# Reciprocal roots by ScalarE and VectorE instead of GpSimd's power, and the order of the banks in which x is turned

## The chip, the cores and the metric

The kernel runs on one NeuronCore of a Trainium2 chip. The metric is the device time of the whole program in microseconds (us). The core has a matrix engine (TensorE, "PE" in the rows; its weight loads are "PEld"), an elementwise engine (VectorE, "DVE"), an engine for activation functions (ScalarE, "ACT"), a general engine (GpSimd, "POOL") and SyncE ("SP"), which here only issues DMA transfers. Each engine runs its own stream of instructions in order; they are kept in step by semaphores, counters that one engine raises and another waits for. SBUF is the on-chip memory of 128 partitions; PSUM is the memory into which TensorE writes its results.

## The reference

A two-layer encoder on 1024 tokens of width 1024. Per layer: one combined projection of the normed x; differential attention, latent attention (MLA) and multi-scale pooling on its parts; an output projection; and a mixture of experts. The change touches only the first stage, the projection and its norms:

```python
def _rms_norm(x, g):
    xf = x.astype(jnp.float32)
    y = xf * lax.rsqrt(jnp.mean(xf * xf, axis=-1, keepdims=True) + RMS_EPS)
    return (y * g.astype(jnp.float32)).astype(x.dtype)
...
        h = _rms_norm(x, norm1_g[l])
        proj = h @ w_in[l]
        dq, dk, dv, cq, ckv, kr, pu = jnp.split(proj, IN_SPLITS, axis=-1)
        dq = _rms_norm(dq.reshape(b, s, DIFF_HEADS, 2, DIFF_QK_DIM), diff_q_norm_g[l])
        dk = _rms_norm(dk.reshape(b, s, DIFF_HEADS, 2, DIFF_QK_DIM), diff_k_norm_g[l])
...
        q = (_rms_norm(cq, mla_q_lat_norm_g[l]) @ mla_w_uq[l]).reshape(b, s, MLA_HEADS, MLA_NOPE_DIM + MLA_ROPE_DIM)
        kv = (_rms_norm(ckv, mla_kv_lat_norm_g[l]) @ mla_w_ukv[l]).reshape(b, s, MLA_HEADS, MLA_NOPE_DIM + MLA_V_DIM)
        q_nope = _rms_norm(q[..., :MLA_NOPE_DIM], mla_q_nope_norm_g[l])
        q_rope = _rotate(_rms_norm(q[..., MLA_NOPE_DIM:], mla_q_rope_norm_g[l]),
                         cos[None, :, None, :], sin[None, :, None, :])
        k_nope = _rms_norm(kv[..., :MLA_NOPE_DIM], mla_k_nope_norm_g[l])
        k_rope = _rotate(_rms_norm(kr, mla_k_rope_norm_g[l]), cos[None], sin[None])
```

So each token's row of the projection needs 19 reciprocal roots (16 for the heads of the differential queries and keys, one each for the two latents and the rotary key), and each row of the MLA queries and keys 12 more.

## The kernel before

A layer has three phases, with a barrier over all engines between them: phase 1 projects and norms, phase 2 is attention, pooling, output projection and routing, phase 3 the experts. Within a phase the order of the work on each engine is written out by hand; waits count semaphores, and a table at the top of the file holds how often each count is used in a layer (`USES`) and in a step of a loop (`LOOP_USES`).

Phase 1 walks over eight tiles of 128 tokens. The normed x of a tile (`xn1`) is turned on TensorE by eight transposes of 128x128 (`turn_x`, L688), four into each of the PSUM banks PA and PB; ScalarE copies PA, VectorE copies PB, into one of two buffers `hT1`. The projection has five chunks of columns (`project`, L695), each in its own PSUM bank of PS; ScalarE copies them into `pj` and `V` (L1065). TensorE's order in the body for tile i is: projection chunk 0; the turning of the normed differential queries and keys of tile i-1 (`turn_maps`, L716, which waits for `pj_normed`); chunk 4; the turning of the pooling input and the latents (`turn_rest`, L723 to L728); chunk 3; the MLA query product (`up_q`, L733, L734); chunk 1; the MLA key and value product (`up_kv`, L739); the turning of x of tile i+1 (`turn_x`); chunk 2; and the turning of the MLA queries and keys of tile i-1 (`turn_mla`, L746, which waits for `mla_normed`). The bodies for tiles 1 to 6 are a loop of three steps of two; tile 7 stands behind it, without `turn_x`, and then the rest of its work alone.

VectorE's order per body: keys out of PB (L1263); x of tile i+1 combined (L1306) and normed (L1314, L1317); the pooling input and the MLA products out of PB (L1261); its half of the turned x (L1261); `norm_mla` for tile i-1 (L1364 to L1388); `measure_projected` for tile i (the means of squares, L1338 to L1343); the MLA keys out of PB (`keep_mla`, L1263); `norm_projected` for tile i (L1347 to L1358). The squares of the projection (`square_projected`, L1331) are taken inside `norm_mla`, between asking for its reciprocal roots and waiting for them. `settle` is a wait of VectorE for its own last instruction.

A reciprocal root is computed so: VectorE writes mean square plus epsilon into `st[:, 1]` and raises `var_ready`; GpSimd raises it to the power -0.5 (L1736) into `st[:, 2]` and raises `rstd_ready`; VectorE waits for that. In phase 1 this happens three times a tile: 1 column for x, 12 for the MLA heads, 19 for the projection.

At the stage's end SyncE, once all chunks are copied, loads what phase 2 needs (ALiBi bias, window counts, `w_out`; L1855, L1906, L1907). ScalarE stores each tile's queries to DRAM (L1085), and waits for the store before it writes the next ones into the same buffer.

Of the kernel before, what the change touches and what calls it, by code (L numbers as in the profile page):

```python
# [27 lines left out]
ALU = mybir.AluOpType  # L28
ACT = mybir.ActivationFunctionType
# [6 lines left out]
NT = SEQ // P  # L36
# [26 lines left out]
EPS = 1e-6  # L63
# [46 lines left out]
class Counts:  # L110
# [22 lines left out]
    def loop(self, eng, key, first, end, by=1):  # L133
# [9 lines left out]
        for k, c in self.all.items():  # L143
            used = c.k + c.per_step * first - start[k]
            if used:
# [58 lines left out]
         'yf': 24,  # L204
         'small': 1},
 'dve': {'phase': 20,
         'step': 441,
         'tb': 144,
         'mine': 144,
         'xsq': 16,  # L210
         'rstd': 40,
         'kept': 40,
# [18 lines left out]
         'out': 16,  # L231
         'small': 1,
         'wr': 1,
         'lgf': 8,
         'lgk': 8},
 'pool': {'phase': 20,
          'step': 13,
          'var': 40,
          'inv': 4,
# [52 lines left out]
               'yb': 6}},  # L292
 'act': {'p1': {'ta': 8, 'mine': 8, 'x': 2, 'pf': 10, 'qst': 2},
         'p2': {'ta': 22, 'mine': 22, 'biased': 16, 'max': 8, 'xup': 4},
         'p3': {'ta': 6, 'mine': 6, 'guf': 6, 'dn': 6, 'yf': 6}},
 'dve': {'p1': {'step': 52,
                'tb': 12,
                'mine': 12,
                'xsq': 2,
                'rstd': 6,  # L300
                'kept': 10,
                'x': 2},
         'p2': {'step': 30,
# [20 lines left out]
                'yf': 6}},  # L324
 'pool': {'p1': {'var': 6},
          'p2': {'var': 2},
# [12 lines left out]
def program(nc, x, w_in, w_uq, w_ukv, pool_w, w_out, w_router, w_gate, w_up, w_down,  # L339
# [8 lines left out]
    with ctx, nc.allow_low_precision(reason="whole numbers below 2**24 become indices"):  # L348
# [137 lines left out]
        def expert_in(t, band):  # L486
# [7 lines left out]
            "phase_done", "carried", "consts_loaded", "small_ready", "lam_exp", "lam_sum", "step_dve", "step_pool",  # L494
            "win_loaded0", "x_loaded", "gain_loaded", "x_squared", "var_ready", "rstd_ready", "xn_ready",
            "ta_full", "ta_free", "tb_full", "tb_free", "proj_full", "proj_kept", "pj_normed", "mla_normed",
# [161 lines left out]
        def _(pe):  # L658
# [24 lines left out]
            def turn_x():  # L683
                pe.wait_ge(s.xn_ready, xn.next())
                for c, bank, full, k0 in ((tb, PB, s.tb_full, 4), (ta, PA, s.ta_full, 0)):
                    pe.wait_ge(c.sem, c.next())
                    for k in range(4):
                        t = pe.transpose(bank[:, k * P:(k + 1) * P], xn1[:, (k0 + k) * P:(k0 + k + 1) * P], ident)  # L688
                    t.then_inc(full, 1)
# [344 lines left out]
        def _(act):  # L1034
# [8 lines left out]
            yfree = n.on(s.y_free, "yf")  # L1043
            small_r = n.on(s.small_ready, "small")

            def scaled(out_, in_, scale):
# [3 lines left out]
            def square_x():  # L1050
                act.wait_ge(s.x_combined, xl.next())
                act.activation(xn1, xt1, ACT.Square, accum_out=st[:, 0, 20:21]).then_inc(s.x_squared, 1)

            def keep_x(odd):
# [33 lines left out]
            def phase1():  # L1088
# [6 lines left out]
                keep_projected(0, ORDER)  # L1095
                keep_x(1)

                def body(i, odd, last):
# [7 lines left out]
                    if not last:  # L1106
                        keep_x(1 - odd)
                    keep_projected(i, ORDER[4:])
                    keep_mla(i - 1)
                with n.loop(act, "p1", 0, NT // 2 - 1) as j:  # L1110
                    body(j * 2 + 1, 1, False)
                    body(j * 2 + 2, 0, False)
                body(T, 1, True)
                keep_queries()
                keep_latents()
                keep_mla(T)
                act.wait_ge(s.q_stored, qst.last())
# [115 lines left out]
        def _(dve):  # L1233
# [12 lines left out]
            outf = n.on(s.out_full, "out")  # L1246
            smr = n.on(s.small_ready, "small")
            wrl, lgf, lgk = n.on(s.wr_loaded, "wr", 32), n.on(s.logits_full, "lgf"), n.on(s.logits_kept, "lgk")

# [20 lines left out]
            def over(a, m):  # L1270
                return a.unsqueeze(1).broadcast_to([a.shape[0], m, a.shape[1]])

            def rsqrt_asked(t):
# [59 lines left out]
            def measure_projected():  # L1333
# [8 lines left out]
                settle()  # L1342
                dve.tensor_scalar(st[:, 1, 0:NSTAT], st[:, 0, 0:NSTAT], EPS, None, ALU.add).then_inc(s.var_ready, 1)  # L1343

            def norm_projected(i):

                dve.wait_ge(s.rstd_ready, rstd.next())  # L1347
                v = pj[:, 0:O_LAT].rearrange("p (g d) -> p g d", g=16)
# [12 lines left out]
            def norm_mla(i, final=False):  # L1361
# [13 lines left out]
                settle()  # L1375
                dve.tensor_scalar(st[:, 1, 0:12], st[:, 0, 0:12], EPS, None, ALU.add).then_inc(s.var_ready, 1)
                if not final:
                    square_projected()
                dve.wait_ge(s.rstd_ready, rstd.next())
                do(dve.tensor_tensor(qc[:, :, 0:NOPE], q[:, :, 0:NOPE], bc(st[:, 2, 0:4], NOPE), ALU.mult))  # L1380
# [345 lines left out]
        def _(pool):  # L1726
# [35 lines left out]
            def phase1():  # L1762
                rsqrt(20, 1)
                rsqrt(20, 1)
                rsqrt(0, NSTAT)

                def body(last):
                    if not last:
                        rsqrt(20, 1)
                    rsqrt(0, 12)  # L1770
                    rsqrt(0, NSTAT)
                with n.loop(pool, "p1", 0, NT // 2 - 1):
                    body(False)
                    body(False)
                body(True)
                rsqrt(0, 12)

# [372 lines left out]
```

## Time and profile before

| | us |
|---|---|
| median of 3 runs | 2302.78 (2299.72 to 2304.72) |
| the profiled execution | 2300.53 |
| its span | 2298.7 |
| TensorE busy | 2016.4 (88%) |
| VectorE busy | 1113.5 (48%) |
| ScalarE busy | 526.0 (23%) |
| GpSimd busy | 323.2 (14%) |

The span is the time from the first to the last instruction in the trace of the profiled execution. Phase 1 takes 12.5 to 353 us in layer 0 and 1133 to 1483 in layer 1 (from ScalarE's first table load to its last store of queries in the timeline). An engine's busy time holds its instructions alone; its waits are in the list of waits, and what ended a wait stands in brackets behind an instruction in the timeline.

### The profile page before, as it was taken

What the parts mean: (1) busy time and instruction counts of PE and PEld (TensorE: products, weight loads), DVE (VectorE), ACT (ScalarE), POOL (GpSimd) and SP (SyncE); (2) the same over time, 40 slices, a digit from 0 to 9 for tenths busy, and PEclk for the clock granted to TensorE, in tenths of its full rate; (3) what the DMA queues carried; (4) which work ended last, traced back from release to release, by engine and by line L of the source; (5) the groups of instructions that cost most, each with busy time, mean ns of one, the idle gap of its engine ahead of it and who ended that gap; (6) DMA issues with size and microseconds to landing.
All of it is one profiled execution on the core that took longest, in us unless ns stands there. A gap on an engine that the chain in (4) does not pass through costs nothing.

```text
span 2298.7 us, 34310 instructions
## 1 busy us (share of the span) xinstructions
PE 2016.4 (88%) x12264; PEld 1065.6 (46%) x12264; DVE 1113.5 (48%) x2181; ACT 526.0 (23%) x970; POOL 323.2 (14%) x207
## 2 busy tenths in 40 slices
PE   6989877999999879999498989589999996999991
PEld 3545434666556533333154545256666664333330
DVE  3444436666666542332134444476666665333323
ACT  1111112444343311111011111133444341111110
POOL 0111116000000011121002111340000000111110
PEclk9999977999999989999799999699999998999996
DMA  6101031211111379999721110403211115899995
GB/s 234 46 28 55 27 128 56 92 56 66 62 55 55 156 294 399 393 406 365 263 95 50 75 58 37 156 19 110 70 58 55 63 38 221 334 397 397 387 362 235
DMA packets 90970, 370.83 MB, mean 161 GB/s; under 512 B 14320, under 2 KB 15472, under 8 KB 72432
## 3 DMA queue, kind: packets, MB, share of 16 engines
q1 hardware_dynamic: 72432, 314.49, 36.0%
q0 software_dynamic: 13824, 33.58, 3.8%
q10 hardware_dynamic: 4608, 21.37, 2.3%
q8 instruction: 64, 1.05, 0.2%
q14 instruction: 42, 0.34, 0.0%
HBM read 323.25 MB, written 62.91 MB: 168 GB/s over the span
## 4 chain that ended last, share of the span: by engine, by line
issue 63%; PE 19%; DMA 8%; POOL 7%; DVE 2%; POOLq 1%; SPq 0%; ACT 0%; PEldq 0%; DVEq 0%; ACTq 0%
PE PS L967 11%; DMA work<-h_dram,work 6%; PE PS L983 5%; POOL st L1736 5%; DMA work<-y_dram 1%; POOL wreg L1758 1%; POOL wreg L1747 1%; PE PA L956 1%; POOL put L1759 1%; PE PB L956 1%; DVE work L1653 0%; POOLq L532 0%; DMA y_dram<-work 0%; PE PS L990 0%; DMA q_dram<-work 0%
## 5 line engine op out<-in xcount | busy, mean ns | idle before, releaser
L1736 POOL TENSOR_TENSOR st<-st,cst 128x4 f32<-128x4 f32 (+3 forms) x80 | 149.8, 1873 | 1373.9 <-DVE st L1473 493.7
L967 PE MATMUL PS<-wreg,work 128*32 128x512 f32 x1920 | 284.0, 597 | 0.0
L1261 DVE COPY work<-PB 128x512 f32<-128x512 f32 (+1 forms) x232 | 157.5, 679 | 234.4 <-PE PB L739 107.4
L695 PE MATMUL PS<-wreg 128*128 128x512 f32 (+2 forms) x640 | 241.2, 530 | 2.2 <-ACT wreg L1056 2.2
L876 PE MATMUL PS<-wreg,work 128*128 128x512 f32 x512 | 227.5, 598 | 0.7
L967 PE MATMUL PS<-qreg,work 128*32 128x512 f32 x1152 | 226.0, 594 | 0.0
L1445 DVE CUSTOM_DVE_ANT_0 work<-PS,wreg 128x1024 f32<-128x1024 f32 x128 | 152.6, 1220 | 99.6 <-PE PS L802 97.9
L1124 ACT ACTIVATE work<-work,mn 128x1024 f32<-128x1024 f32 x128 | 146.8, 1147 | 201.5 <-DVE mn L1445 199.7
L695 PE MATMUL PS<-wreg,work 128*128 128x512 f32 (+2 forms) x480 | 184.0, 537 | 0.0
L695 PEld LDWEIGHTS PS<-wreg 128*128 128x128 f32 x640 | 119.8, 192 | 105.2 <-issue 90.4
L967 PEld LDWEIGHTS PS<-wreg,work 128*32 128x32 f32 x1920 | 75.1, 110 | 174.1 <-issue 169.5
L876 PEld LDWEIGHTS PS<-wreg,work 128*128 128x128 f32 x512 | 94.8, 190 | 122.0 <-issue 118.7
L1674 DVE TENSOR_TENSOR work<-work,PS 128x256 f32<-128x256 f32 x48 | 20.2, 421 | 269.9 <-ACT work L1194 269.9
L983 PE MATMUL PS<-wreg,work 128*32 128x512 f32 x960 | 144.4, 592 | 0.0
L824 PEld LDWEIGHTS PS<-qreg,work 128*128 128x128 f32 x1024 | 120.6, 192 | 42.2 <-issue 40.9
L824 PE MATMUL PS<-qreg,work 128*128 128x128 f32 x1024 | 128.7, 279 | 6.2 <-ACT work L1133 6.2
L695 PEld LDWEIGHTS PS<-wreg,work 128*128 128x128 f32 x480 | 91.3, 196 | 78.2 <-issue 67.1
L983 PE MATMUL PS<-qreg,work 128*32 128x512 f32 x576 | 115.4, 592 | 1.6 <-DVE work L1680 1.6
L651 POOL DMA_INDIRECT y_dram<-work x48 | 48.2, 1005 | 459.2 <-DVE work L1653 252.1
L1128 ACT ACTIVATE work<-PS,mn 128x1024 f32<-128x1024 f32 x64 | 71.4, 1115 | 162.2 <-DVE mn L1448 162.2
L1133 ACT COPY work<-PA 128x512 f32<-128x512 f32 x144 | 83.0, 576 | 64.0 <-PE PA L815 43.3
L1653 DVE COPY work<-PS 128x512 f32<-128x512 f32 x48 | 33.2, 692 | 127.0 <-PE PS L983 127.0
(194 smaller groups left out, 2714.1 us busy)
## 6 DMA issues: line engine op xcount, KB each, us to landing
wreg<-in_w_gate SPq DMA_DIRECT2D x40, 1024.0 KB, 7.6
wreg<-in_w_up SPq DMA_DIRECT2D x40, 1024.0 KB, 11.5
wreg<-in_w_down SPq DMA_DIRECT2D x40, 1024.0 KB, 12.9
qreg<-in_w_gate SPq DMA_DIRECT2D x24, 1024.0 KB, 11.1
qreg<-in_w_up SPq DMA_DIRECT2D x24, 1024.0 KB, 13.8
qreg<-in_w_down SPq DMA_DIRECT2D x24, 1024.0 KB, 13.0
out<-work SPq DMA_DIRECT2D x32, 512.0 KB, 2.6
wreg<-in_alibi SPq DMA_DIRECT2D x16, 1024.0 KB, 5.5
```

Source lines behind the costliest of these rows:

```text
L651: return pool.indirect_dma_start(out=y_dram[:, :], out_offset=bass.IndirectOffsetOnAxis(ap=eids[0:n, q, 1:2], axis=0), in_=Y[0:n, r, :], i ...
L695: t = pe.matmul(PS[:, c * HALF:c * HALF + w], hT1[odd][:, k, :], win[:, k, c0:c0 + w], start=(k == 0), stop=(k == KD - 1))
L824: t = pe.matmul(OD[:, u, :], AT[0][:, k, :], V[:, k, u * DV:(u + 1) * DV], start=(k == 0), stop=(k == NT - 1))
L876: t = pe.matmul(OUT[half], catT[:, k, :], wo[:, k, half * HALF:(half + 1) * HALF], start=(k == 0), stop=(k == 5))
L967: m = pe.matmul(GU[rows, :].rearrange("p (m n) -> p m n", m=2), gT[r][:, k, rows], gate_up_of(home(expert_in(t, b), g))[:, :, k, :], start ...
L983: m = pe.matmul(DN[rows, ns], hT[:, f, rows], down_of(home(expert_in(t, b), g))[:, f, ns], start=(f == 0), stop=(f == 1))
L1124: act.activation(E[:, m % 4, :], SC[:, m % 2, :], ACT.Exp, scale=-1.0, bias=mn[:, m:m + 1], accum_out=rs[:, m:m + 1]).then_inc(s.exp_done, 1)
L1128: act.activation(E[:, m % 4, :], S[m % 2], ACT.Exp, bias=mn[:, m:m + 1], accum_out=rs[:, m:m + 1]).then_inc(s.exp_done, 1)
L1133: act.copy(dst[:, 0:4, :], PA[:, :].rearrange("p (k t) -> p k t", k=4)).then_inc(s.ta_free, 1)
L1261: t = dve.tensor_copy(dst, src)
L1445: dve.tensor_tensor_reduce(SC[:, m % 2, :], S[m % 2], bias[:, u, :], 1.0, 3.0e38, ALU.add, ALU.min, mn[:, m:m + 1]).then_inc(s.biased, 1)
L1736: pool.tensor_tensor(st[:, 2, c0:c0 + w], st[:, 1, c0:c0 + w], cst[:, K_NH:K_NH + w], ALU.pow).then_inc(s.rstd_ready, 1)
```

## The change

Three things are changed, all in phase 1. The 12 and the 19 reciprocal roots are computed without GpSimd: ScalarE takes the square root of `st[:, 1]` into `st[:, 2]`, VectorE takes its reciprocal and corrects it by one Newton step (three further instructions, each waiting for the one before). ScalarE's roots stand before its copy of chunk 2, and behind its store of the queries. GpSimd keeps the one column for x. And `turn_x` turns the first half of x into PA first and the second half into PB, where PB came first before.

```diff
@@ -290,16 +292,17 @@
- 'act': {'p1': {'ta': 8, 'mine': 8, 'x': 2, 'pf': 10, 'qst': 2},
+ 'act': {'p1': {'ta': 8, 'mine': 8, 'x': 2, 'pf': 10, 'qst': 2, 'ms': 4},
...
@@ -682,7 +685,7 @@
             def turn_x():
                 pe.wait_ge(s.xn_ready, xn.next())
-                for c, bank, full, k0 in ((tb, PB, s.tb_full, 4), (ta, PA, s.ta_full, 0)):
+                for c, bank, full, k0 in ((ta, PA, s.ta_full, 0), (tb, PB, s.tb_full, 4)):
                     pe.wait_ge(c.sem, c.next())
...
@@ -1050,6 +1054,10 @@
+
+            def roots(w):
+                act.wait_ge(s.ms_ready, msr.next())
+                act.activation(st[:, 2, 0:w], st[:, 1, 0:w], ACT.Sqrt).then_inc(s.root_ready, 1)
...
@@ -1094,6 +1102,7 @@
                 square_x()
                 keep_projected(0, ORDER)
                 keep_x(1)
+                roots(NSTAT)
...
@@ -1105,14 +1114,17 @@
                     keep_projected(i, ORDER[1:4])
                     if not last:
                         keep_x(1 - odd)
+                    roots(12)
                     keep_projected(i, ORDER[4:])
                     keep_mla(i - 1)
+                    roots(NSTAT)
...
                 body(T, 1, True)
                 keep_queries()
                 keep_latents()
+                roots(12)
                 keep_mla(T)
...
@@ -1269,6 +1282,18 @@
+            def invert_roots(w):
+                dve.wait_ge(s.root_ready, rootr.next())
+                t, v, r = st[:, 0, 0:w], st[:, 1, 0:w], st[:, 2, 0:w]
+                do(dve.reciprocal(r, r))
+                settle()
+                do(dve.scalar_tensor_tensor(t, v, -0.5, r, ALU.mult, ALU.mult))
+                settle()
+                do(dve.tensor_tensor(t, t, r, ALU.mult))
+                settle()
+                do(dve.scalar_tensor_tensor(r, t, 1.5, r, ALU.add, ALU.mult))
+                settle()
...
@@ -1340,11 +1365,11 @@
-                dve.tensor_scalar(st[:, 1, 0:NSTAT], st[:, 0, 0:NSTAT], EPS, None, ALU.add).then_inc(s.var_ready, 1)
+                dve.tensor_scalar(st[:, 1, 0:NSTAT], st[:, 0, 0:NSTAT], EPS, None, ALU.add).then_inc(s.ms_ready, 1)
 
             def norm_projected(i):
 
-                dve.wait_ge(s.rstd_ready, rstd.next())
+                invert_roots(NSTAT)
...
@@ -1373,10 +1398,10 @@
-                dve.tensor_scalar(st[:, 1, 0:12], st[:, 0, 0:12], EPS, None, ALU.add).then_inc(s.var_ready, 1)
+                dve.tensor_scalar(st[:, 1, 0:12], st[:, 0, 0:12], EPS, None, ALU.add).then_inc(s.ms_ready, 1)
                 if not final:
                     square_projected()
-                dve.wait_ge(s.rstd_ready, rstd.next())
+                invert_roots(12)
...
@@ -1762,18 +1787,8 @@
             def phase1():
                 rsqrt(20, 1)
                 rsqrt(20, 1)
-                rsqrt(0, NSTAT)
-
-                def body(last):
-                    if not last:
-                        rsqrt(20, 1)
-                    rsqrt(0, 12)
-                    rsqrt(0, NSTAT)
-                with n.loop(pool, "p1", 0, NT // 2 - 1):
-                    body(False)
-                    body(False)
-                body(True)
-                rsqrt(0, 12)
+                with n.loop(pool, "p1", 0, NT - 2):
+                    rsqrt(20, 1)
```

On VectorE, in `norm_mla` in the loop's first body, these instructions stood before (`work` holds the MLA products and their squares, `st` the statistics; ISA and REGISTER_ALU rows belong to waits; x4x64 and the like are shapes):

```order
L1374 TENSOR_TENSOR st<-st,cst 128x12
L1256 REGISTER_ALU
L1376 TENSOR_SCALAR st<-st 128x12
L1329 ISA
L1331 TENSOR_TENSOR work<-work 128x1376
L1379 REGISTER_ALU
L1380 TENSOR_TENSOR work<-work,st 128x4x64
```

and these stand there now:

```order
L1354 ISA
L1356 TENSOR_TENSOR work<-work 128x1376
L1287 ISA
L1289 RECIPROCAL st<-st 128x12
L1269 REGISTER_ALU
L1291 SCALAR_TENSOR_TENSOR st<-st 128x12
L1269 REGISTER_ALU
L1293 TENSOR_TENSOR st<-st 128x12
L1269 REGISTER_ALU
L1295 SCALAR_TENSOR_TENSOR st<-st 128x12
L1269 REGISTER_ALU
L1405 TENSOR_TENSOR work<-work,st 128x4x64
```

Between the squares of the projection and the scaling of the MLA queries there is no wait for GpSimd any more but one for ScalarE, and four small instructions, each with its wait for the last.

On ScalarE, in the loop's first body, after the copy of the turned x (the COPY from PA), there stood before the copy of chunk 2 into `qreg`, the scaling of the turned MLA queries and the store of the queries:

```order
L1056 COPY work<-PA 128x512
L1061 REGISTER_ALU
L1065 ISA
L1065 COPY qreg<-PS 128x512
L1082 REGISTER_ALU
L1047 ACTIVATE work<-PA,der 96x512
L1084 REGISTER_ALU
L1085 ISA
L1085 DMA q_dram<-work 128x1024
```

and now, directly behind the same copy (L1064), the roots stand before the copy of chunk 2 and behind the store:

```order
L1059 ISA
L1060 ACTIVATE st<-st 128x12
L1069 REGISTER_ALU
L1073 ISA
L1073 COPY qreg<-PS 128x512
L1090 REGISTER_ALU
L1051 ACTIVATE work<-PA,der 96x512
L1092 REGISTER_ALU
L1093 ISA
L1093 DMA q_dram<-work 128x1024
L1059 REGISTER_ALU
L1060 ACTIVATE st<-st 128x19
```

The root and the exponent need different function tables. ScalarE's stream has a table load for the root once, ahead of the loop, and one for the exponent at the start of phase 2; no load stands in the loop. The first place, before the loop:

```order
L1064 COPY wreg<-PA 128x512
L1059 ISA
L1060 ACT_TABLE_LOAD
L1060 ACTIVATE st<-st 128x19
L135 UNCONDITIONAL_BRANCH
```

The load stands between the copy of the turned x and the first root; the second is in front of the first exponent, behind the barrier.

## Rows read from the trace of the kernel before

**Rows 1.** The page's strip of TensorE's granted clock, in tenths, 40 slices.

```profile
PEclk9999977999999989999799999699999998999996
```

**Rows 2.** Waits of TensorE, 60 to 322 us: total, times, longest.

```profile
PE PA L746 <- DVE work L1388: 12.4, 6, 2.2
PE PB L688 <- DVE work L1261: 4.7, 6, 0.8
PE PA L716 <- DVE work L1358: 3.2, 4, 2.0
```

**Rows 3.** TensorE's windows: length, busy, clock, DMA; and waits, 390 to 810.

```profile
170.00:180.00 10.00, 9.67 (x26) 0.83 0.13 52
...
PE PS L837 <- DVE work L1261: 12.3, 8, 1.6
```

**Rows 4.** Timeline, 120 to 185 us: start, duration, instruction, idle before it.

```profile
121.75 0.66 PE L688 MATMUL PB<-cst,work 128*128 128x128 f32 x4 [0.79 <-DVE work L1261]
...
122.25 0.60 PE L688 MATMUL PA<-cst,work 128*128 128x128 f32 x4
...
122.68 7.03 PE L695 MATMUL PS<-wreg,work 128*128 128x512 f32 x16
...
125.68 0.17 DVE L1376 TENSOR_SCALAR st<-st 128x12 f32<-128x12 f32 x1
...
125.78 1.59 DVE L1331 TENSOR_TENSOR work<-work 128x1376 f32<-128x1376 f32 x1
125.94 3.57 POOL L1736 TENSOR_TENSOR st<-st,cst 128x12 f32<-128x12 f32 x1 [17.58 <-DVE st L1376]
...
129.54 0.42 DVE L1380 TENSOR_TENSOR work<-work,st 128x256 f32<-128x256 f32 x1 [2.17 <-POOL st L1736]
...
131.95 0.64 PE L746 MATMUL PA<-cst,work 128*96 128x128 f32 x4 [2.23 <-DVE work L1388]
...
133.86 0.75 DVE L1263 TENSOR_SCALAR qreg<-PB,cur 96x512 f32 x1
133.99 3.37 POOL L1736 TENSOR_TENSOR st<-st,cst 128x19 f32<-128x19 f32 x1 [4.49 <-DVE st L1343]
...
137.40 1.23 DVE L1349 TENSOR_TENSOR work<-work,st 128x1024 f32<-128x1024 f32 x1 [2.79 <-POOL st L1736]
...
140.30 0.65 PE L716 MATMUL PA<-cst,work 128*128 128x128 f32 x4 [0.41 <-DVE work L1358]
...
171.36 8.60 PE L695 MATMUL PS<-wreg,work 128*128 128x512 f32 x16
```

**Rows 5.** Timeline: small instructions of ScalarE and VectorE elsewhere.

```profile
19.95 0.20 ACT L1092 ACTIVATE der<-der 128x2 f32<-128x2 f32 x1
...
367.62 0.16 DVE L1454 RECIPROCAL rc<-rs 128x2 f32<-128x2 f32 x1
...
367.82 0.27 DVE L1456 TENSOR_SCALAR cf<-rs,rc,der 128x1 f32<-128x1 f32 x1
```

**Rows 6.** Timeline of ScalarE at two places, and waits, 60 to 330.

```profile
12.52 1.28 ACT L1052 ACT_TABLE_LOAD   x1 [12.52 <-issue]
...
361.31 1.15 ACT L1124 ACTIVATE work<-work,mn 128x1024 f32<-128x1024 f32 x1 [8.33 <-DVE mn L1445]
...
ACT work L1047 <- PE PA L716: 60.1, 7, 10.4
...
POOL st L1736 <- DVE st L1314: 55.9, 6, 10.1
```

**Rows 7.** Timeline at the loop's entry and the stage's end, layer 0.

```profile
59.60 1.22 DVE L1349 TENSOR_TENSOR work<-work,st 128x1024 f32<-128x1024 f32 x1 [3.50 <-POOL st L1736]
...
332.29 1.11 PE L716 MATMUL PA<-cst,work 128*128 128x128 f32 x4 [6.77 <-DVE work L1358]
...
333.70 0.69 ACT L1047 ACTIVATE work<-PA,der 128x512 f32<-128x512 f32 x1 [8.23 <-DMA q_dram<-work]
...
349.24 0.42 DVE L1380 TENSOR_TENSOR work<-work,st 128x256 f32<-128x256 f32 x1 [2.38 <-POOL st L1736]
```

More of the change, by code:

```diff
@@ L204 @@
          'yf': 24,
-         'small': 1},
+         'small': 1,
+         'ms': 16},
  'dve': {'phase': 20,
-         'step': 441,
+         'step': 505,
          'tb': 144,
@@ L210 @@
          'xsq': 16,
-         'rstd': 40,
+         'rstd': 24,
          'kept': 40,
@@ L232 @@
          'small': 1,
+         'root': 16,
          'wr': 1,
@@ L237 @@
           'step': 13,
-          'var': 40,
+          'var': 24,
           'inv': 4,
@@ L292 @@
                'yb': 6}},
- 'act': {'p1': {'ta': 8, 'mine': 8, 'x': 2, 'pf': 10, 'qst': 2},
+ 'act': {'p1': {'ta': 8, 'mine': 8, 'x': 2, 'pf': 10, 'qst': 2, 'ms': 4},
          'p2': {'ta': 22, 'mine': 22, 'biased': 16, 'max': 8, 'xup': 4},
          'p3': {'ta': 6, 'mine': 6, 'guf': 6, 'dn': 6, 'yf': 6}},
- 'dve': {'p1': {'step': 52,
+ 'dve': {'p1': {'step': 68,
                 'tb': 12,
@@ L299 @@
                 'xsq': 2,
-                'rstd': 6,
+                'rstd': 2,
                 'kept': 10,
-                'x': 2},
+                'x': 2,
+                'root': 4},
          'p2': {'step': 30,
@@ L324 @@
                 'yf': 6}},
- 'pool': {'p1': {'var': 6},
+ 'pool': {'p1': {'var': 1},
           'p2': {'var': 2},
@@ L494, in program @@
             "phase_done", "carried", "consts_loaded", "small_ready", "lam_exp", "lam_sum", "step_dve", "step_pool",
-            "win_loaded0", "x_loaded", "gain_loaded", "x_squared", "var_ready", "rstd_ready", "xn_ready",
+            "win_loaded0", "x_loaded", "gain_loaded", "x_squared", "var_ready", "rstd_ready", "ms_ready", "root_ready", "xn_ready",
             "ta_full", "ta_free", "tb_full", "tb_free", "proj_full", "proj_kept", "pj_normed", "mla_normed",
@@ L1044, in _ @@
             small_r = n.on(s.small_ready, "small")
+            msr = n.on(s.ms_ready, "ms")
             def scaled(out_, in_, scale):
@@ L1247, in _ @@
             smr = n.on(s.small_ready, "small")
+            rootr = n.on(s.root_ready, "root")
             wrl, lgf, lgk = n.on(s.wr_loaded, "wr", 32), n.on(s.logits_full, "lgf"), n.on(s.logits_kept, "lgk")
```

## The prediction

> **What bounds the kernel now.** I read the page first. TensorE is the busiest engine, and the strip of its granted clock is mostly 9 with some lower digits [rows 1]. So I asked of the projection stage, the only one that the change touches: where does TensorE wait, and where is its clock low? The list of waits over the loop of layer 0 (60 to 322 us) has three lines [rows 2]: six waits of at most 2.2 us, 12.4 us in all, before the turning of the MLA queries and keys (PA, L746), which wait for VectorE's L1388; six of 0.8 us, 4.7 in all, before the turning of x (PB, L688), which wait for VectorE's copy out of PB; and four, 3.2 in all, before the turning of the normed projection (L716), which wait for L1358. The same list over layer 1's loop has the same lines to 0.1 us. The last of the four is the loop's entry (2.0 us); the other three are 0.4 each.
>
> The timeline of one tile shows what these waits are made of [rows 4]. The variance of the MLA heads is ready at 125.85 (L1376: 125.68 and 0.17). GpSimd's power starts at 125.94 and takes 3.57; VectorE does the next squares beside it (L1331, 125.78 and 1.59, so to 127.37), then stands idle 2.17 and goes on at 129.54 (L1380). Its chain ends in L1388, and TensorE, which had finished its projection at 129.71 (122.68 and 7.03), waits 2.23, to 131.95. So GpSimd's power is on the path. The second power of a tile (133.99, 3.37 us) holds VectorE until 137.40 (idle 2.79), and TensorE feels 0.41 of it at 140.30. Thus one tile is bound by VectorE's chain from the last MLA product (L739) to L746, and for the rest by TensorE.
>
> The granted clock gives a second term. In 10-us windows it is 1.00 nearly throughout the loop, but 0.83 in three windows of each layer, one of them 170 to 180 [rows 3]. There the projection behind the wait takes 8.60 us where its neighbour takes 7.03 [rows 4]: half clock (1.2 GHz for 2.4), which costs 1.6. All three spells of a layer's loop begin at an L746 just after its wait. In phase 2, in contrast, the granted clock is 1.00 over 390 to 800 us though TensorE waits 1.6 us before L837 once a tile [rows 3].
>
> **The change, part by part.** Swapping the banks: x goes first into PA, which is free, and only its second half waits for PB. PB is freed at the same time as before, so VectorE's copy of it does not move, nor does the chain behind it. TensorE starts the last projection 0.43 to 0.50 earlier (the pitch from L688's PB to PA is 122.25 less 121.75), which it then waits away at L746. Taken alone this is worth 0 in the loop. At the stage's entry it costs: PB is now turned last, VectorE copies it 0.4 to 0.5 later, and its squares of tile 0 start that much later.
>
> The root on ScalarE: its nearest row is the Exp on 128x2, 0.20 us [rows 5]; I take 0.22 for 19 columns and 0.03 for each handover. In front of the power of the MLA heads ScalarE is idle (it stands at its wait for the last projection), so the root is ready at about 126.15, well inside VectorE's squares. After the projection's variance (133.9) ScalarE has just sent its q tile; VectorE copies out of PB until 134.61 (L1263, 133.86 and 0.75), which covers the root too.
>
> The four new VectorE instructions: each depends on the one before. Dependent small ones start 0.20 apart (reciprocal L1454 at 367.62, L1456 behind it at 367.82) [rows 5]. An instruction with two pointer scalars, L1456, takes 0.27, and 0.31 would be the pitch after it. I take 0.21, so 0.84 for four; at 0.31 it is 1.24. The lower end is 0.17 each, 0.68, their bare duration (L1376).
> - MLA heads: VectorE is free at 127.29 (the next instruction starts some 0.08 before the modelled end), and goes on at 127.29 + 0.84 + 0.02 = 128.15 for 129.54: 1.39 us earlier.
> - Projection: 134.53 + 0.84 + 0.03 = 135.40 for 137.40: 2.0 earlier.
>
> At L746 TensorE gains 1.39 in each of 7 tiles. At L716 pj is ready 3.4 earlier than before, more than the 0.41 that TensorE waited, so this wait goes; what is late next there is TensorE itself. At the loop's entry VectorE asked for the power, stood idle 3.50 us from 56.10, and began L1349 at 59.60 [rows 7]; the new chain begins it at 56.10 + 0.28 + 0.84 = 57.22, 2.38 earlier, less 0.5 for the swap: 1.87, nearly all of the 2.0 wait. Per layer:
> - entry 1.9; L746 7 x 1.39 = 9.7; L716 in the three tiles with a wait 1.2.
> - Half clock: after the change TensorE ends the projection at 129.25 and L746 starts at 130.56: a wait of 1.3 us. That is below the 1.6 at L837, of which phase 2 of layer 0 has eight without a fall, and well below the 2.0 to 2.2 behind which the clock fell in half of the tiles. I take all three spells as gone: 3 x 1.57 plus the little that they hid = 5.0.
> - The stage's end: TensorE waits 6.77 for pj (332.29) and then ScalarE waits for the store of q, until 333.70 [rows 7]. That store queues behind the load of the ALiBi bias and its followers, which the last projection sets off and which do not move; the store itself is issued 1.39 earlier. If it landed no earlier, nothing more than some 1.2 of the 3.4 would show; if it comes ahead of part of the loads, all does. So 0 to 2.0 beyond the 1.39 already counted; I take 1.7.
> - The last tile's power stands alone: VectorE idles 2.38 before 349.24. From L1376's end 0.28 + 0.84 replaces 2.39: 1.28.
>
> Sum 1.9 + 9.7 + 1.2 + 5.0 + 1.7 + 1.3 = 20.8 us, for two layers 41.6. The profiled execution took 2300.53 (span 2298.7), so 2258.9; it lies 2.2 below the median of the three runs. I predict **2260**.
>
> Moves that cost nothing as I read it: GpSimd keeps only x's power, before which it idled 9 us on average [rows 6]. ScalarE must now load the root's table once a layer and the exponent's again, 1.28 each [rows 6]: the first falls into its idleness of 10.4 us before the first queries are copied (the longest of the seven before L1047), the second before the first exponent of phase 2, where it idles 8.33. Were a cover gone, 1.3 each, 5.1 in all.
>
> The Trainium skill, "ScalarE: Activation LUTs", section "Table sets: the hidden batching unit", speaks against this change: exp and sqrt lie in different sets, and calls should be batched by set; by its section "What ACT_TABLE_LOAD costs" each switch is 1.28 and a drain of 1.38 us, 2.66 together. The load's 1.28 agrees with [rows 6]; the drain no row here shows. By the page the four switches would cost 10.6 us if nothing hid them; within 8.33 and 10 us of idleness they fit, so the sum is the same. The Trainium skill, "VectorE: DVE Perf Modes", section "First, the fixed hardware budget", says that reciprocal repeats its divide step 8 times; for 12 columns an estimate from that is 0.1 us more a call, some 1.6 us in all. The 128x2 row (0.16) is too narrow to show it.
>
> **The rivals.**
> 1. The spells of half clock stay (or begin behind 1.3-us waits). For: I can't say from the trace why three of six waits brought one. Against: L837. Then 10 us come back: 2269.
> 2. The small VectorE instructions are dearer than 0.21 (reciprocal on 19 columns, pointerless three-operand ones). At 0.31, 0.4 a call: about 10 calls a layer on the path, 8 us; with the stage's end at its lower bound (3.4) and a few spells: 2272 to 2280.
> 3. Slower: VectorE's four steps take the place of the power as the wait. The place is between L1331 and L1380; they replace 0.84 + 1.39 = 2.23 us, so the point is 0.56 us an instruction. At 0.65 each call loses 0.4, 16 calls 6 us, and the wait at L746 grows to 2.6, with a spell behind all instead of half, 10 us more: 2316. Against: every small row of VectorE is at 0.15 to 0.31.
> 4. Nothing shows, since another limit (x's loads, the queues) holds each tile. Against: those waits are absent from the list [rows 2]. 2300.
>
> **How the numbers follow.** Forecast 0.61, rival 1 0.20, rival 2 0.12, rival 3 0.04, rival 4 0.03. A difference under 0.2% (4.6 us) could not be told from none. All of the first three are faster: 0.93; same 0.03; slower 0.04. The forecast's own range is 2252 to 2267; with rivals 1 and 2, 2248 to 2276.
>
> **What would show it.** In the new trace: the wait before the turning of MLA queries 1.2 to 1.4 in each tile; none before the turning of pj in the loop; the wait for PB before x's second half about 0.3; no 10-us window of the loop below 1.00; VectorE's four new instructions 0.8 to 0.9 from first start to the next work; roots of 0.2 us with no wait of VectorE for them in the loop; the distance from one tile's L746 to the next 2.0 us less than that of a tile at full clock before. I am wrong if it shrinks by less than 1 us, if the root is late behind a copy or a table load, or if the fall of the clock stays.

## The result: 2263.7 us for 2301.3, and the profile after

| | before | after |
|---|---|---|
| median of 4 runs each, us | 2301.25 (2298.89 to 2304.72) | 2263.71 (2261.51 to 2266.57) |
| ratio | | 0.9832, 95% interval 0.9815 to 0.9850 |
| span of the profiled execution | 2298.7 | 2259.8 |
| TensorE busy | 2016.4 | 2001.3 |
| VectorE busy | 1113.5 | 1134.4 |
| GpSimd busy | 323.2 | 210.8 |

The change makes the kernel 37.5 us faster; 2260 was forecast, with 2252 to 2267 as the likeliest case's own range. The page's strip of the granted clock, which answers to [rows 1]:

```profile
PEclk9999978999999989999799999699999997999996
```

The slices of phase 1 are at 9 but for its end (the 7 and 8 in layer 0, the first 6 in layer 1). There TensorE waits for a good part of the time and runs at half clock, before the change as after it, so its rows of that stretch are longer than those of the loop (L719 1.11 us for 0.60). In 10-us windows (length, TensorE busy, clock, DMA share, GB/s) the loop of layer 0 is at 1.00 from 60 to 310 us; the stretch that answers to the window of [rows 3]:

```profile
170.00:180.00 10.00, 10.00 (x47) 1.00 0.17 59
```

Next the list of waits of TensorE over the loop of layer 0, now 60 to 305 us (total, times, longest), which answers to [rows 2]:

```profile
PE PA L749 <- DVE work L1413: 6.4, 6, 1.1
PE PB L691 <- DVE work L1274: 2.1, 6, 0.3
PE PA L719 <- DVE work L1383: 0.2, 1, 0.2
```

The wait before the turning of the MLA queries (L746 before, L749 now) has halved, 12.4 us to 6.4; that for PB went from 4.7 to 2.1; that for pj is gone but for 0.2 at the loop's entry. The timeline of one tile (start, duration, engine and line, shape, idle time before) answers to [rows 4]:

```profile
116.45 0.60 PE L691 MATMUL PA<-cst,work 128*128 128x128 f32 x4
...
117.40 0.66 PE L691 MATMUL PB<-cst,work 128*128 128x128 f32 x4 [0.35 <-DVE work L1274]
117.89 7.03 PE L698 MATMUL PS<-wreg,work 128*128 128x512 f32 x16
...
121.33 0.17 DVE L1401 TENSOR_SCALAR st<-st 128x12 f32<-128x12 f32 x1
121.43 1.59 DVE L1356 TENSOR_TENSOR work<-work 128x1376 f32<-128x1376 f32 x1
121.54 0.21 ACT L1060 ACTIVATE st<-st 128x12 f32<-128x12 f32 x1 [3.86 <-DVE st L1401]
122.94 0.22 DVE L1289 RECIPROCAL st<-st 128x12 f32<-128x12 f32 x1
123.19 0.17 DVE L1291 SCALAR_TENSOR_TENSOR st<-st 128x12 f32<-128x12 f32 x1
123.40 0.17 DVE L1293 TENSOR_TENSOR st<-st 128x12 f32<-128x12 f32 x1
123.61 0.17 DVE L1295 SCALAR_TENSOR_TENSOR st<-st 128x12 f32<-128x12 f32 x1
123.81 0.42 DVE L1405 TENSOR_TENSOR work<-work,st 128x256 f32<-128x256 f32 x1
...
125.93 0.64 PE L749 MATMUL PA<-cst,work 128*96 128x128 f32 x4 [1.01 <-DVE work L1413]
...
127.94 0.22 ACT L1060 ACTIVATE st<-st 128x19 f32<-128x19 f32 x1 [0.65 <-DVE st L1368]
128.51 0.26 DVE L1289 RECIPROCAL st<-st 128x19 f32<-128x19 f32 x1
...
129.45 1.23 DVE L1374 TENSOR_TENSOR work<-work,st 128x1024 f32<-128x1024 f32 x1
...
133.71 0.60 PE L719 MATMUL PA<-cst,work 128*128 128x128 f32 x4
```

The root is done at 121.75, long before VectorE has finished its squares; four small instructions of 0.20 to 0.25 pitch follow without idle time, and from the variance (L1401) to the scaling (L1405) it is 2.48 us where it was 3.86 (125.68 to 129.54 in [rows 4]). The distance from one tile's MLA turning to the next is 36.28 and 36.39 in turn, in all tiles of both loops; before it was 38.3 to 38.4, and 39.4 to 39.6 where the clock fell.

Where the time came from, by the starts of three instructions in both timelines (the turning of the first pj, of the last body's MLA heads, and of the last MLA heads):

| stretch, us | layer 0 | layer 1 | forecast per layer |
|---|---|---|---|
| start of the layer to the first pj | 1.3 | 2.2 | 1.9 |
| to the last body's MLA turning | 16.9 | 16.9 | 9.7 + 1.2 + 5.0 = 15.9 |
| to the last MLA turning | 1.4 | 1.7 | 1.7 + 1.3 = 3.0 |
| sum | 19.6 | 20.8 | 20.8 |

Phases 2 and 3 together are 1.5 us longer in this pair of profiles (layer 0 +4.3, layer 1 and the end -2.8), which makes up the 38.9 between the spans. Two short spells of half clock in phase 2 lay in layer 1 before and lie in layer 0 now. They are worth 3.0 us together, in the one layer for the worse and in the other for the better, and cancel: in the profiles of the two kernels and in a second one of the kernel before (`before_again`), phase 2, from its first matmul (L802, L805 now) to the first of phase 3 (L935, L938 now), takes 454.6 us without a spell (twice), 456.1 with one, 457.6 and 457.7 with two and 459.2 with three. The 1.5 us lie behind it, in phase 3 (1.3 in layer 0, 0.2 in layer 1 and the end); no run isolates their cause.

### The profile page after: what moved, and what is told of

It is laid out like the page before. It is cut to its first block, busy times and chain, and to the rows that moved or that the text cites. A ratio compares the mean times of both kernels' runs of the same rounds, so it can differ in the third digit from the quotient of the medians.

```text
span 2259.8 us, 34566 instructions
## 1 busy us (share of the span) xinstructions
PE 2001.3 (89%) x12264; PEld 1060.0 (47%) x12264; DVE 1134.4 (50%) x2309; ACT 537.7 (24%) x1006; POOL 210.8 (9%) x175
## 4 chain that ended last, share of the span: by engine, by line
issue 41%; PE 39%; DMA 9%; DVE 6%; POOL 4%; POOLq 1%; ACT 0%; SPq 0%; DVEq 0%; ACTq 0%
PE PS L698 13%; PE PS L970 11%; DMA work<-h_dram,work 6%; PE PS L986 6%; PE PS L708 3%; DMA work<-y_dram 1%; POOL wreg L1783 1%; POOL wreg L1772 1%; DMA q_dram<-work 1%; PE PA L959 1%; POOL put L1784 1%; DVE work L1274 1%; PE PB L959 1%; PE PB L742 1%; PE PB L737 1%
## 5 line engine op out<-in xcount | busy, mean ns | idle before, releaser
L698 PE MATMUL PS<-wreg,work 128*128 128x512 f32 (+2 forms) x480 | 178.3, 524 | 0.0
L1761 POOL TENSOR_TENSOR st<-st,cst 128x1 f32<-128x1 f32 (+1 forms) x48 | 40.4, 842 | 1282.5 <-DVE st L1339 496.5
L1206 ACT ACTIVATE work<-PS 128x256 f32<-128x256 f32 x48 | 18.4, 384 | 329.7 <-PE PS L970 329.7
```

Source lines behind the costliest of these rows:

```text
L698: t = pe.matmul(PS[:, c * HALF:c * HALF + w], hT1[odd][:, k, :], win[:, k, c0:c0 + w], start=(k == 0), stop=(k == KD - 1))
```

## The experiments

### The two halves of the change

`swap_only` is the kernel before with this edit; `roots_only` is the changed kernel without it:

```diff
             def turn_x():
                 pe.wait_ge(s.xn_ready, xn.next())
-                for c, bank, full, k0 in ((tb, PB, s.tb_full, 4), (ta, PA, s.ta_full, 0)):
+                for c, bank, full, k0 in ((ta, PA, s.ta_full, 0), (tb, PB, s.tb_full, 4)):
```

> The kernel before with x turned into PA first; the roots stay with GpSimd. If the swap is absorbed by the wait for the MLA chain: the wait before L746 grows from 2.06 to 2.5 us a tile, the distance from tile to tile at full clock stays 38.4 us, the loop's waits for PB shrink to 0.35, and the time is that of before, give or take 0.2%. If longer waits bring the fall of the clock more often, there are 4 to 6 spells of half clock a loop for 3, and up to 8 us are lost. Rival (the swap carries a real part of the change's 37 us): 5 us or more faster than before.

> The changed kernel with x turned into PB first, as before. If the whole gain is in the roots: the wait before the MLA turning is 0.6 us, the wait for PB 0.79, the distance from tile to tile 36.3 us, and the time is that of the changed kernel within 0.2%, if anything 0.5 us a layer less since tile 0's squares start earlier. Rival (swap matters): 5 us or more slower than the changed kernel.

Measured: `swap_only` 2302.52 for 2300.64, ratio 1.0000 (0.9990 to 1.0011, 10 runs against 13): no difference. `roots_only` 2262.56, ratio 0.9823 (0.9799 to 0.9846): the changed kernel's time. The waits of TensorE in the loop of layer 0, first `swap_only`:

```profile
PE PA L746 <- DVE work L1388: 15.0, 6, 2.7
PE PA L716 <- DVE work L1358: 3.5, 4, 2.4
PE PB L688 <- DVE work L1261: 2.1, 6, 0.3
```

and `roots_only`:

```profile
PE PB L691 <- DVE work L1274: 4.7, 6, 0.8
PE PA L749 <- DVE work L1413: 3.7, 6, 0.7
```

The swap takes 2.6 us of wait away at PB and 2.6 come back before the MLA turning (12.4 to 15.0): what TensorE saves it waits away 7 us later, since VectorE's chain has not moved. The longest wait of L716, at the loop's entry, is 2.4 for 2.0: that is the price of turning PB last where VectorE's squares wait for it.

### Each of the two roots alone

`mla_only` gives the projection's 19 roots back to GpSimd, `proj_only` the MLA heads' 12. The edit of `mla_only` (GpSimd's own loop gets `rsqrt(0, NSTAT)` back, ScalarE loses `roots(NSTAT)`); that of `proj_only` is the same for the 12 columns:

```diff
-                dve.tensor_scalar(st[:, 1, 0:NSTAT], st[:, 0, 0:NSTAT], EPS, None, ALU.add).then_inc(s.ms_ready, 1)
+                dve.tensor_scalar(st[:, 1, 0:NSTAT], st[:, 0, 0:NSTAT], EPS, None, ALU.add).then_inc(s.var_ready, 1)
...
-                invert_roots(NSTAT)
+                dve.wait_ge(s.rstd_ready, rstd.next())
```

> The changed kernel with the 19 roots of the projection given back to GpSimd; the 12 of the MLA heads stay on ScalarE and VectorE. My theory: no spells of half clock in the loop (wait before the MLA turning about 1.1), but the wait before the turning of pj is back at 0.4 a tile, in all tiles (some 0.5 with the lost overlap), and 1.5 to 2 us at the stage's end and 1 at the entry: 6 to 10 us slower than the changed kernel, 2270 to 2274. Rival (each of the two powers is worth half): 2282.

> The changed kernel with the 12 roots of the MLA heads given back to GpSimd; the 19 of the projection stay on ScalarE and VectorE. My theory: the wait before the MLA turning is 2.5 us again in each tile, the distance at full clock 37.8 us, the clock falls in half of the tiles or more, and the gain on before is 0.5 us a tile and 1 at the entry: 8 to 10 us, 2292, less up to 8 if every wait of 2.5 brings a spell. Rival (halves): 2282.

Measured: `mla_only` 2274.47, ratio 0.9881 (0.9862 to 0.9900); `proj_only` 2283.83, ratio 0.9926 (0.9909 to 0.9942). The MLA heads' roots alone bring 26 us, the projection's alone 17: more together than the change's 38. With either alone nearly all spells of half clock are gone from the loops (none and one), so that what they cost is counted in both. The waits of `mla_only` in the loop of layer 0:

```profile
PE PA L749 <- DVE work L1411: 6.3, 6, 1.1
PE PA L719 <- DVE work L1381: 4.8, 7, 2.4
```

and of `proj_only`:

```profile
PE PA L749 <- DVE work L1411: 14.6, 6, 2.5
```

`mla_only` came out 0.5 us above the top of what was expected: its tiles are 36.9 to 37.0 us long, 0.6 above the changed kernel where 0.4 to 0.5 was put down, and it is 10.8 us slower in the whole. `proj_only` missed: 2292 was expected, 2284 came. Its waits are as expected (2.4 to 2.5 us, tiles of 37.7), but only one of the twelve brought a spell of half clock. So the length of the wait may not be what decides, and the next experiments ask that.

### The wait made longer again: what does the clock follow?

`pad2`, `pad5` and `pad8` are the changed kernel with that many small instructions in the chain of the MLA heads; their result is thrown away:

```diff
                 invert_roots(12)
+                if not final:
+                    for _ in range(5):
+                        do(dve.tensor_tensor(st[:, 0, 0:12], st[:, 1, 0:12], st[:, 1, 0:12], ALU.mult))
+                        settle()
```

> The changed kernel with two more small dependent VectorE instructions behind the 12 roots of the MLA heads, in the seven tiles before the last (their result is thrown away). Each costs its pitch, 0.21 us, on the path: wait before the MLA turning 1.5 in place of 1.06, distance 36.75, 14 x 0.42 = 5.9 us slower than the changed kernel, 2269 to 2270. Clock: if the length of the wait decides, no spell of half clock in the loops. Rival (the small instructions are hidden): no change.

> The same with five: wait 2.1 us, as long as before the change; distance 37.4; 14 x 1.05 = 14.7 us slower than the changed kernel, 2278, without the clock. If the length of the wait decides on the clock, about six of the twelve waits in the loops bring a spell of half clock (1.6 us each, 10 us more: 2288). Rival (another thing decides, as the one spell behind twelve waits of 2.4 us in proj_only suggests): any other number; with none, 2278.

> The kernel with five small instructions more (pad5), unchanged, profiled once more: waits of 2.0 to 2.15 us again. If length alone decided, about half of the twelve would bring half clock; pad5's profile had one. A different number than one at the same waits would say that neither the length nor the program decides.

> Eight small instructions more: wait before the MLA turning 2.7 us, distance 38.0, 14 x 1.68 = 23.5 us slower than the changed kernel, 2287, plus 1.6 for each spell. If longer waits bring more spells, there are more than before's six in twelve: 2300 or so. If the length does not matter within this reach, zero to six: 2287 to 2297.

> The kernel before, unchanged, profiled once more. If something fixed in the program decides which of the waits of 2.0 to 2.2 us bring half clock, the same three tiles of each layer show it again. If it is a matter of how the waits fall in time, other tiles or another number do, and the rest of the loops is the same to 0.1 us.

Measured: `pad2` 2268.29 (ratio 0.9853, 0.9829 to 0.9877); `pad5` 2280.48 (0.9895, 0.9865 to 0.9925; its four runs go from 2270.5 to 2283.2); `pad5_again` 2277.6, `pad8` 2294.0 and `before_again` 2298.5, one run each. The tiles are longer than the changed kernel's by 0.40, 1.02 and 1.63 us, 0.20 for each small instruction: there is no cover for any of them. This bears out VectorE's chain as the bound, and the price at which the four new ones were taken.

A spell of half clock shows in a 10-us window (columns: length, TensorE busy, clock, DMA share, GB/s). `pad5_again` has its only one here; the tile around it takes 39.1 us, its neighbours 37.3 to 37.4:

```profile
190.00:200.00 10.00, 9.65 (x29) 1.00 0.00 0
...
200.00:210.00 10.00, 7.97 (x21) 0.83 0.13 52
```

The count over all profiles, twelve waits in the two loops of each (the last body, behind the loop, is not counted: TensorE runs out of projection there, and in every profile it goes to half clock at that turning or within 7 us of it and stays there to the end of the stage):

| kernel | wait before the MLA turning, us | followed by half clock |
|---|---|---|
| late_square, best (below) | none | 0 and 0 |
| roots_only | 0.6 to 0.7 | 0 |
| after, mla_only, store_first (below) | 1.0 to 1.1 | 0, 0 and 0 |
| pad2 | 1.4 to 1.5 | 0 |
| before, before_again | 2.0 to 2.2 | 6 and 4 |
| pad5, pad5_again | 2.0 to 2.15 | 1 and 1 |
| proj_only | 2.4 to 2.5 | 1 |
| swap_only | 2.4 to 2.7 | 5 |
| pad8 | 2.65 to 2.75 | 5 |

Up to 1.5 us no wait of 60 brought a spell, from 2.0 up 23 of 84 did. Within the second group the count does not grow with the length: the kernel before and `pad5` wait equally long, and have ten and two. Nor does the program alone fix it: the same kernel before shows six and then four. But it has a say: the four are behind the third and the sixth wait of each loop, where four of the six were too (the other two were behind the first of each loop). So the place of a wait counts for something besides its length; what it is about the place stays open. `pad8` has five spells where up to six were expected if the length did not matter, and more if it did. `pad5` is, but for one spell, 14 us slower than the changed kernel by the sum of its small instructions; 16.8 were measured.

### Two remedies

`late_square` takes the projection's squares out of the chain of the MLA heads:

```diff
-                if not final:
-                    square_projected()
                 invert_roots(12)
...
                 dve.tensor_tensor(qc[:, :, NOPE:MQ], rt[:, :, :], rt2[:, :, :], ALU.add).then_inc(s.mla_normed, 1)
+                if not final:
+                    square_projected()
```

> The changed kernel with the squares of the projection (1.59 us on VectorE) moved from in front of the 12 roots to behind the MLA chain. The root of ScalarE is ready 0.28 us after it is asked for, so the chain gets 1.59 less 0.28 shorter, TensorE's wait of 1.06 before the MLA turning goes in 14 tiles, and the chain to the turning of pj, which had 1.5 us of slack, gets no longer: 14 x 1.06 = 15 us faster than the changed kernel, 2249. Rival: the squares now push pj's turning by 1.59, TensorE waits there instead, and half or more of the gain is given back: 2256 to 2264.

Measured: 2249.68, ratio 0.9777 to the kernel before (0.9760 to 0.9795): 14.0 us below the changed kernel, 15 expected. One tile of its timeline:

```profile
119.85 0.17 DVE L1401 TENSOR_SCALAR st<-st 128x12 f32<-128x12 f32 x1
120.06 0.21 ACT L1060 ACTIVATE st<-st 128x12 f32<-128x12 f32 x1 [3.86 <-DVE st L1401]
120.31 0.23 DVE L1289 RECIPROCAL st<-st 128x12 f32<-128x12 f32 x1 [0.28 <-ACT st L1060]
...
123.09 1.58 DVE L1356 TENSOR_TENSOR work<-work 128x1376 f32<-128x1376 f32 x1
123.30 0.64 PE L749 MATMUL PA<-cst,work 128*96 128x128 f32 x4
...
131.35 0.65 PE L719 MATMUL PA<-cst,work 128*128 128x128 f32 x4
```

VectorE waits 0.28 us for the root, the squares stand behind the chain, and TensorE waits neither before L749 nor before L719. A tile takes 35.4 us. What had covered GpSimd's 3.6 us was a burden once the root took 0.2.

`store_first` lets SyncE's loads for phase 2 wait for the seventh store of the queries:

```diff
                 sp.wait_ge(s.proj_kept, keptc.next(5 * NT))
                 steady(sp)
+                sp.wait_ge(s.q_stored, qst.value(NT - 1))
+                steady(sp)
```

> The changed kernel with SyncE's loads for phase 2 at the end of the stage held back until the seventh store of the queries has landed. If the store queues behind these loads (9.0 us to landing, 2.6 in the loop), it now lands before the turned queries are ready, ScalarE's wait for it (316.38 in place of 313.6) goes, and 1.5 to 2.8 us a layer are gained: 2258 to 2261. Rival: the last store, 26 us later, now queues behind the load of w_out, and the gain is given back: 2262 to 2265.

Measured: 2258.28, ratio 0.9808 (0.9791 to 0.9826). The end of the stage in layer 0, first in the changed kernel (SPq and ACTq rows are the issue of a transfer):

```profile
306.23 0.64 SPq L1870 DMA_DIRECT2D wreg<-in_alibi  x1
...
307.31 0.36 ACTq L1093 DMA_DIRECT2D q_dram<-work  x1
...
312.12 1.11 PE L719 MATMUL PA<-cst,work 128*128 128x128 f32 x4 [5.13 <-DVE work L1383]
...
316.38 0.69 ACT L1051 ACTIVATE work<-PA,der 128x512 f32<-128x512 f32 x1 [8.17 <-DMA q_dram<-work]
317.12 0.48 PE L729 MATMUL PA<-cst,work 128*128 128x128 f32 x1 [1.50 <-ACT work L1051]
```

then in `store_first`:

```profile
307.81 0.36 ACTq L1093 DMA_DIRECT2D q_dram<-work  x1
...
310.54 0.64 SPq L1870 DMA_DIRECT2D wreg<-in_alibi  x1
...
312.62 1.11 PE L719 MATMUL PA<-cst,work 128*128 128x128 f32 x4 [5.12 <-DVE work L1383]
...
313.85 0.69 ACT L1051 ACTIVATE work<-PA,der 128x512 f32<-128x512 f32 x1 [5.13 <-PE PA L719]
...
315.91 0.42 PE L729 MATMUL PA<-cst,work 128*128 128x128 f32 x1
```

The transfer lists of the two (size, median us to landing) say the same of the store, in the changed kernel from 300 to 330 us and in `store_first` from 300 to 336:

```profile
q_dram<-work ACTq DMA_DIRECT2D x1, 512.0 KB, 9.0
```

```profile
q_dram<-work ACTq DMA_DIRECT2D x2, 512.0 KB, 2.6
```

In the changed kernel the store is issued behind 1 MB of bias, lands 9.0 us later, and ScalarE starts 4.26 us behind L719. With the store ahead, it lands in 2.6, ScalarE waits for TensorE alone and starts 1.23 us behind L719. Of these 3.0 us, 1.7 reach TensorE: its L729 starts 5.00 us behind L719 in the one and 3.29 in the other. The stretch from the last body's MLA turning to the last one is 23.85 us for 25.63 and 25.38, that is 1.8 and 1.5 in the two layers; the median fell by 5.4, of which these 3.3 are explained (the two profiled executions differ by 3.3) and the rest lies within the spread of either kernel's runs. The rival, a late last store, does not show.

`best` has both, the squares staying in front of the roots in the last body alone:

> The changed kernel with both remedies: the squares behind the MLA chain (in the last tile's body in front of the roots, as in the changed kernel, since there the turning of pj is bare), and SyncE's loads held back until the seventh store of the queries has landed. If the two act on different waits, the loop keeps late_square's 35.4 us a tile and the end keeps store_first's 23.9 from the last body's MLA turning to the next: about 1 us a layer below late_square, 2247 to 2248. Rival: the end gives nothing once the squares have moved: 2250.

Measured: 2248.66 over 5 runs, ratio 0.9769 (0.9754 to 0.9784), the lowest median, but it cannot be told from `late_square` by time (2249.68). From the first MLA turning to the last it takes 236.1 us in layer 0 where `late_square` takes 236.7: 0.6 a layer and not 1.0. The result lies between the forecast (2247 to 2248) and the rival (2250). In `late_square` the store was no longer in the way: there the MLA turning comes earlier, the store is issued only 0.10 us behind the bias (0.15 in layer 1), and it lands in 3.5 us (3.6) and not in 9.0, before pj is turned:

```profile
300.26 0.63 SPq L1870 DMA_DIRECT2D wreg<-in_alibi  x1
300.36 0.36 ACTq L1093 DMA_DIRECT2D q_dram<-work  x1
306.90 1.11 PE L719 MATMUL PA<-cst,work 128*128 128x128 f32 x4 [6.90 <-DVE work L1383]
308.13 0.69 ACT L1051 ACTIVATE work<-PA,der 128x512 f32<-128x512 f32 x1 [5.41 <-PE PA L719]
```

What `best` has ahead of it comes in the last two tiles: with the squares in front of the roots the last body takes 34.9 us for 33.9, and the stretch behind it 24.0 for 25.6. How much of this needs the store ahead of the loads, no run tells.

## Why the prediction was right, and where a step of it failed

- *The bound.* Right: TensorE, but VectorE's chain from L739 to L746 in each tile. `pad2`, `pad5` and `pad8` show the chain without slack, 0.20 us for each small instruction.
- *The swap is absorbed, and costs a little at the entry.* Right: `swap_only` 1.0000, the waits 4.7 to 2.1 and 12.4 to 15.0. The changed kernel's wait before the MLA turning is 1.0 to 1.1 and not the 1.3 of the forecast; `roots_only` shows 0.6.
- *The entry, 1.9.* Measured 1.3 in layer 0 and 2.2 in layer 1. In layer 0 the turning of x there began 0.4 later than before (51.45 for 51.05), the swap took another 0.4, and the four small instructions took 1.07 (57.22 to 58.29), so that L1374 began at 58.29 where 57.22 was forecast.
- *Root 0.22, four VectorE instructions 0.84.* Measured 0.21 and 0.22, and 0.87 (122.94 to 123.81) and 0.94 (128.51 to 129.45). The reciprocal takes 0.22 and 0.26 where its neighbours take 0.17 and 0.18. The gain from the MLA heads' roots is 1.38 a tile for 1.39.
- *The Trainium skill*, "VectorE: DVE Perf Modes", section "First, the fixed hardware budget": reciprocal repeats its divide step 8 times. The trace agrees in direction, at about half the size: 0.05 us more than the neighbour on 12 columns, where the estimate was 0.1, and 0.08 on 19.
- *Table loads hidden.* Right. The two stand here, before the loop and at the start of phase 2, and the next work of ScalarE waits for something else both times:

```profile
52.74 1.28 ACT L1060 ACT_TABLE_LOAD   x1
...
56.97 0.22 ACT L1060 ACTIVATE st<-st 128x19 f32<-128x19 f32 x1 [2.95 <-DVE st L1368]
...
336.41 1.28 ACT L1136 ACT_TABLE_LOAD   x1 [3.05 <-ACTq L535]
...
341.66 1.15 ACT L1136 ACTIVATE work<-work,mn 128x1024 f32<-128x1024 f32 x1 [3.97 <-DVE mn L1470]
```

- *The wait for pj goes.* Right; `mla_only` prices it at 0.6 a tile, since TensorE's transposes also overlap the end of the projection when nothing holds them (0.41 was taken).
- *The three spells go, 5.0 a layer.* The number held: none in the changed loops, and the stretch with them gained 16.9 for 15.9. The reason given for it was too simple. I had it that a wait of 1.3 brings none because it is shorter than those of 2.0. For waits up to 1.5 us the profiles agree, 0 of 60. But `pad5`, `pad5_again` and `proj_only` wait 2.0 to 2.5 us and have one spell each, so a wait as long as before's need not cost it. How much of the 5.0 the kernel before loses differs from one profile to the next: six spells, then four. A tile with a spell was only some 1.1 us longer than one without (39.4 to 39.6 for 38.3 to 38.4), since the 1.57 of the spell stand there in place of the wait for pj (0.41); the rest of the 16.9 comes from the 2.0 us by which every tile at full clock got shorter (1.4 for the roots, 0.6 for pj).
- *The end of the stage, 1.7 for the store and 1.3 for the last power.* This is the step that failed. The last power gave 1.23 (1.33 from L1401 to L1405, for 2.56). The store term, put at 1.7, gave 0.2 in layer 0 and 0.4 in layer 1. In layer 0 pj was ready 2.0 earlier behind the last body's MLA turning (6.20 us for 8.19), but the store was issued 1.4 nearer to the loads and landed 9.0 us later in place of 8.2, and ScalarE's wait for it took 1.7 of the 2.0. The prediction read ScalarE's start at 333.70 as a wait for the store that a shorter chain would shorten. But before the change that wait cost TensorE nothing: its next turning stood 3.29 us behind L716, as far as in `store_first`:

```profile
335.58 0.42 PE L726 MATMUL PA<-cst,work 128*128 128x128 f32 x1
```

In the changed kernel it stands 5.00 behind. The lower bound of the forecast (0) was nearly the right end; I took 1.7, as if the store would come ahead of part of the loads. `store_first` shows the cause, and recovers 1.5 to 1.8 a layer. The miss is 1.3 to 1.6 a layer; the loop gave 1.0 a layer more than forecast, so that phase 1 as a whole gained 40.4 us for 41.6: the closeness of the total owes something to misses that cancel. Phases 2 and 3, forecast at nothing, took 1.5 in this pair of profiles.

Of the rivals, the second (dearer small instructions, the end at its lower bound) held in its second half only. The first (spells stay) and the third (four steps longer than the power) did not come: the point for the third was 0.56 us an instruction, 0.20 was measured.

## What to carry to other kernels

When a slow step is replaced by a fast one, look at what had been put beside it as cover: here 1.6 us of squares stood in front of a 0.2-us root, and moving them behind the chain brought another 14 us. Swapping the order of work in front of a wait buys nothing unless the chain that ends the wait moves too. At the end of a stage, ask which transfers are already queued ahead of the one that the chain waits for: issuing it earlier is not landing it earlier, unless it gets beside or ahead of them.

## What the runs showed of the hardware that I had not expected

- Half clock (1.2 GHz) after a wait of TensorE is not a function of the wait's length alone: 0 of 60 waits up to 1.5 us, 23 of 84 from 2.0 to 2.75, with as few as one and as many as six in twelve at the same length, and four in a second profile of the kernel that had six, all four at places where the first had them too. What else decides was not settled here.
- A 512-KB store that lands in 2.6 us alone took 7.9 to 9.3 when a load of 1 MB was issued 1.1 to 3.1 us ahead of it and more behind it (the seventh store of both layers, in all eleven profiles with such a gap). Issued 0.10 and 0.15 us behind the same load, in `late_square`, it took 3.5 and 3.6. Where between 0.15 and 1.1 us this turns, no run shows.
- A spell of half clock in phase 2 costs 1.5 us: 454.6, 456.1, 457.6 and 459.2 us with none, one, two and three of them, in the same code.
